# Where TensorE transposes the next pass's inputs in a one-group expert pass

### What is the reference?

```python
def expert_block(args):
    xblk, e = args
    h = xblk @ w1[e] + b1[e]
    return clamped_swiglu(h) @ w2[e] + b2[e]
out = jnp.zeros((N, D), jnp.float32).at[tok_buf].add(yb.astype(jnp.float32) * gate_buf[:, None])
```

### What does the change do?

In one-group passes the wait for the gathered rows and the 8 transposes stand between the two column halves of slot 9, no longer ahead of slot 8. Two-group passes keep their order.

```diff
-                    pe.wait_ge(xg_in, p32 + 64)
-                    for g in range(2):
-                        pe.wait_ge(combined[g], halves[g] + 2)
-                    transpose_x(0, next_x_bank(groups))
+                    def next_x():
+                        pe.wait_ge(xg_in, p32 + 64)
+                        for g in range(2):
+                            pe.wait_ge(combined[g], halves[g] + 2)
+                        transpose_x(0, next_x_bank(groups))
+
+                    if len(groups) == 2:
+                        next_x()
                     down(8, 0)
                     if len(groups) == 2:
                         down(9, 0)
...
                         down(8, 1)
                         transpose_act(2)
                         down(9, 0)
+                        next_x()
                         down(9, 1)
                         transpose_act(3)
```

### What did one profiled run look like?

One profiled execution on the slowest core, in us unless ns is written; L12 is line 12 of the kernel. 1 busy time (PEld: TensorE's weight loads), 2 busy tenths in 40 slices (PEclk: granted clock), 3 DMA queues, 4 the chain that ended last, 5 costly groups with the idle time before them and its releaser, 6 DMA issues.

```text
span 2249.3 us, 34974 instructions
## 1 busy us (share of the span) xinstructions
PE 2150.5 (96%) x11356; PEld 1677.8 (75%) x11357; DVE 1440.6 (64%) x2241; ACT 1140.9 (51%) x1580; POOL 221.5 (10%) x207
## 2 busy tenths in 40 slices
PE   6999988996799999999999999999999999999997
PEld 4443776444579977887797988887779888897895
DVE  3342574446676578768767676768886667667665
ACT  3241353113465467556646555556765455555555
POOL 2000200004100111010101010100100110101001
PEclk9999998997799999999999999999999999999999
DMA  7000402001796669968959595868997668658556
GB/s 259 1 0 19 160 1 75 28 28 48 269 341 235 215 219 356 338 207 317 367 211 314 189 325 180 308 202 311 355 348 288 192 203 293 196 182 316 191 189 220
DMA packets 203286, 477.90 MB, mean 212 GB/s; under 512 B 14775, under 2 KB 20983, under 8 KB 203184
## 3 DMA queue, kind: packets, MB, share of 16 engines
q1 hardware_dynamic: 185758, 438.21, 53.6%
q0 software_dynamic: 17424, 39.17, 7.3%
q10 hardware_dynamic: 66, 0.02, 0.0%
HBM read 468.99 MB, written 32.11 MB: 223 GB/s over the span
## 4 chain that ended last, share of the span: by engine, by line
PE 81%; DMA 8%; issue 3%; DVE 3%; ACT 2%; POOLq 1%; POOL 0%; ACTq 0%; SPq 0%; DVEq 0%
PE ps L1196 17%; PE ps L1197 17%; PE ps L1198 17%; PE ps L949 7%; PE ps L1309 6%; PE ps L1103 5%; DMA out<-y,idx_cur 4%; DMA xg<-token_rows,idx_next 3%; PE ps L1190 2%; PE ps L1054 1%; PE ps L1022 1%; PE ps L1239 1%; PE ps L1259 1%; PE ps L1122 1%; PE ps L945 1%
## 5 line engine op out<-in xcount | busy, mean ns | idle before, releaser
L816 ACT ACTIVATE w_hi<-ring 128x1024 fp32r<-128x1024 f32 x692 | 745.2, 1124 | 466.1 <-PE ps L1198 392.1
L1724 DVE TENSOR_TENSOR w_lo<-ring,w_hi 128x1024 fp32r<-128x1024 f32 x692 | 816.3, 1219 | 209.4 <-ACT w_hi L816 209.3
L1196 PE MATMUL ps<-xT,w_hi 128*128 128x256 f32 x1248 | 354.2, 284 | 0.0
L1198 PE MATMUL ps<-xT,w_lo 128*128 128x256 f32 x1248 | 353.1, 283 | 0.0
L1197 PE MATMUL ps<-xT,w_hi 128*128 128x256 f32 x1248 | 353.1, 283 | 0.0
L1196 PE MATMUL ps<-w_hi,xT 128*128 128x512 f32 x816 | 321.1, 393 | 11.6 <-issue 8.0
L1197 PE MATMUL ps<-w_lo,xT 128*128 128x512 f32 x816 | 320.1, 392 | 0.0
L1198 PE MATMUL ps<-w_hi,xT 128*128 128x512 f32 x816 | 319.4, 391 | 0.0
L1197 PEld LDWEIGHTS ps<-xT,w_hi 128*128 128x128 f32 x1248 | 239.4, 192 | 0.5
L1196 PEld LDWEIGHTS ps<-xT,w_hi 128*128 128x128 f32 x1248 | 239.4, 192 | 0.5
L1198 PEld LDWEIGHTS ps<-xT,w_lo 128*128 128x128 f32 x1248 | 239.4, 192 | 0.0
(11 more groups left out here) (284 smaller groups left out, 2455.6 us busy)
## 6 DMA issues: line engine op xcount, KB each, us to landing
ring<-in_w SPq DMA_DIRECT2D x390, 1024.0 KB, 7.2
xh<-in_x SPq DMA_DIRECT2D x4, 2048.0 KB, 15.9
work<-in_w_out SPq DMA_DIRECT2D x1, 4096.0 KB, 12.8
token_rows<-uT POOLq DMA_DIRECT2D x8, 512.0 KB, 2.9
out<-xh SPq DMA_DIRECT2D x8, 512.0 KB, 4.5
work<-in_w_in SPq DMA_DIRECT2D x2, 1536.0 KB, 18.2
uT<-in_w_mem_kv SPq DMA_DIRECT2D x1, 2048.0 KB, 14.1
ring<-in_w_in SPq DMA_DIRECT2D x1, 1536.0 KB, 17.5
```

What stands on the lines that cost most here:

```text
L816: act_e.activation(hi, raw, ACT.Copy).then_inc(hi_ready, counted(h, whole))
L1196: pe.matmul(acc, hi, whi, start=first, stop=False, skip_group_check=shared)
L1198: return pe.matmul(acc, lo, whi, start=False, stop=last, skip_group_check=shared)
L1724: return dve.tensor_tensor(lo, x, hi.bitcast(F32), ALU.subtract)
```

### How fast was the old version?

| what | before |
|---|---|
| time, median of 3 runs | 2258.93 us |
| time of the profiled execution | 2251.01 us |
| its span, first to last instruction | 2249.3 us |
| mean granted TensorE clock | 0.979 |
| TensorE (PE) busy | 2150.5 us, 96% |
| VectorE (DVE) busy | 1440.6 us, 64% |
| ScalarE (ACT) busy | 1140.9 us, 51% |
| GpSimd (POOL) busy | 221.5 us, 10% |
| chain that ended last: PE, DMA | 81%, 8% |
| of it: scatter into `out`, gather of `xg` | 4%, 3% |
| matmuls from the ring, L1309 (16 in a one-group pass) | 304, 592 ns each |
| transposes of the next inputs, L1190 | 368, 49.1 us busy |

### Faster or slower?

Run time went down by 0.53%.

| | before | after |
|---|---|---|
| median of 5 runs each, one chip | 2255.95 us (2254.59 to 2258.97) | 2244.15 us (2242.33 to 2246.63) |
| ratio | | 0.9947, 95% interval 0.9935 to 0.9959 |
| span of the profiled execution | 2249.3 us | 2244.9 us |
| mean granted clock in it | 0.979 | 0.977 |
| PE busy | 2150.5 us | 2150.8 us |

The change is faster by 0.53%, 11.8 us of the medians. The profiled executions lie only 4.4 us apart.

What follows compares the result with a forecast made beforehand. The prediction took TensorE to bound the kernel in the expert loop. From 2258.93 us it took about 5 us of waits for gathered rows, about 2254 us, and predicted 2253.8 us, range 2249 to 2258.5.

Steps and rivals of the forecast that it cites:

- The wait is real, and some 5 us of work ahead of it outlast it: One-group passes: moving the transposes roughly 5 us later, three times the longest wait, should let the gather land in every pass.
- About 5 us for the ten waits: Gathered-row waits before the transposes: 9.1 us in 10, less some 0.4 us each hidden by the running matmul, about 5 us.
- The sum, 2258.93 - 5, about 2254 us: Whole kernel: the time before less the ten corrected waits, just at the 0.2% mark; 2253.8 us was predicted.
- the reference point: Whole kernel: 2258.93 us, the time before the change from which the forecast subtracted its gain.
- The work that comes forward is ready, and nothing behind waits longer: Slot 8 and slot 9's first half have their activations ready; readers of transposed rows come after the last activation quarter anyway.
- The gather keeps its place in the pass, and the gain is not given back: The gather hangs on its own pass's scatter and indices, so it should keep its place and the gain should stay.
- The rival, that cutting slot 9 costs restarts of half a microsecond a pass: Between slot 9's halves: restarts or a longer later wait, 9.5 us over 19 passes, 2263.5 us; slower by over 0.2%: 0.07.

### Why was the prediction right in its mechanism and wrong in its size?

The main cause of the measured gain: before, TensorE stood in front of the second layer until the second of two gathers had landed, in 7 to 10 of 19 one-group passes, and this lengthened the passes by 7 us (6.95 in one profile, 6.8 in another). The change puts some 5 us of ready work ahead of that wait. With the wait alone put back at its old place and the transposes left in the new one, the kernel took 2255.07 us against 2254.75 of before (ratio 1.0003, 0.9989 to 1.0016): the gain is that wait, to within 2.5 us.

Why the gather was late, from the trace of before around the longest such wait (chain: start, length, what):

```profile
1655.24 9.54 DMA out<-y,idx_cur
...
1666.72 0.20 POOL idx_cur L565
...
1668.34 0.36 POOL xg L542
```

The scatter of the pass before takes 9.54 us, then the indices are copied, then the first gather is issued at 1668.34 and the second, 1.4 us later, at 1669.77; it lands 8.82 us after that, where the quickest took 3.0, and TensorE's transposes begin at 1678.64. Both counted up one semaphore, and TensorE waited for both, but it transposes only the first group. The first gather had landed by then. For these two gathers the trace has:

```profile
DMA to landing us min/median/max: 7.7/8.3/8.8
```

The 8.8 us are the second's, so the first was in 7.7 us behind its issue, at 1676.05, and the wait of 1.64 us began only at 1676.99. In all ten waits of this trace the first gather was in at least 0.76 us before the wait began. The second gather brings many more bytes where the next pass has two groups: 8 of the 10 waits in this profile and all 7 in a second one of the same kernel stood in passes ahead of such a pass. The other two waits, each costing 0.3 us, stood ahead of one-group passes, where the second gather landed 1.2 and 1.5 us behind the first. The DMA view shows the difference in bytes (queue of the gathers from 1666 to 1680 us, ahead of a two-group pass: packets, MB, share of the engines; then from 1628 to 1641, ahead of a one-group pass):

```profile
q0 software_dynamic: 288, 0.85, 15.6%
```

```profile
q0 software_dynamic: 288, 0.37, 8.1%
```

With a semaphore for each gather, and everything else where it was, the kernel took 2246.59 us against 2256.70, and the waits were gone. So the prediction had the wait right but not what it was for: the rows that TensorE needed were there.

Point by point:

- The wait is real, and some 5 us of work ahead of it outlast it: right, no such wait is left. With only half of slot 8 ahead of it, 1.7 us, the kernel already took 2246.07 us, ratio 0.9960; one wait was left.
- About 5 us for the ten waits, 9.1 us in all on the weight loads: too small, and this is the step that failed. The prediction took 0.4 us off each wait as hidden behind the matmul still running, from the starts of the transposes alone: 38.66 us from one to the next against 37.44 undisturbed, 1.22 us for a wait of 1.6. But the transposes behind that wait took 1.09 us on the chain where the others took 0.87; the rows of that chain said so. The whole pass was 1.40 us longer, only 0.2 us less than the wait, and so it was in all ten passes (0.17 to 0.24 us). 9.1 us less ten times 0.2 is 7, as measured.
- The sum, 2258.93 - 5, about 2254 us, and the range from 2249 to 2258.5: wrong, the time was 2244.15. Of the 9.8 us between them, 2 are that term and 3.0 the reference point, which was taken as fixed: 2258.93 us was the median of three runs, and the median of five was 2255.95. The other 4.8 us are the part of the 11.8 us that lies beyond the 7. The kernel before took 2249.05 to 2260.37 us in the executions with a recorded clock, whose mean granted clock lay between 0.980 and 0.973, and at the same clock the two kernels differ by 7 to 9 us. The first five executions of the changed kernel had 0.977 to 0.979; a second set at 0.976 in the mean took 2249.65 us, ratio 0.9966. The profiled execution of before, 2251.01 us, 8 us below the median beside it, had announced that spread. That all of the 4.8 us was clock can't be shown, as the clocks of before in the first comparison were not recorded.
- The work that comes forward is ready, and nothing behind waits longer: right, but for waits of 0.2 us that lengthened no pass. In the same pass of the changed kernel, the low part of the second quarter of the activations ended at 1673.56, slot 9 began at 1677.10; the wait for the transposed inputs at the next pass's start is 5.7 us in 13 times, as before (5.6).
- The gather keeps its place in the pass, and the gain is not given back: right. In that pass the first gather was issued 12.09 us behind the pass's mark before and 11.35 after, and two-group passes kept 63.88 us.
- The rival, that cutting slot 9 costs restarts of half a microsecond a pass: it did not come. A pass without a wait took 37.44 us before and 37.45 after.

### What carries over to other kernels?

Where an engine that is nearly always busy waits for a late transfer, ready work put ahead of the wait can hide it, and the work need only be about as long as the longest wait: here 1.7 us of it left one wait of 1.0 us where the kernel before had 7 to 10 waits. But first ask what the wait counts: here one semaphore counted two gathers, the reader needed one, and a semaphore of its own brought as much (0.9961) as the move in the same comparison (0.9966). The Trainium skill (DMA: Bandwidth & Descriptors, Why a DMA increments its semaphore by 16 and not by 1) asks for one semaphore for each slot in flight and not one for the stream, so that nobody reads too early. No run here shows such an early read; here a semaphore for each gather saved time, since TensorE no longer waited for rows that it did not read.

### What did the runs show of the hardware?

A short wait ahead of TensorE cost most of its length, and how much differed by its place. At the old place each of ten waits of the weight loads, of 0.3 to 1.64 us, lengthened its pass by about 0.2 us less than it lasted. Between the halves of slot 8 a wait of 1.0 us cost 0.4. Ahead of slot 7, 2.95 us before the old place, four waits of 1.25 to 3.71 us cost their whole length, to within 0.03 us. What makes the difference was not tested.

Clock can come on top. With wait and transposes ahead of slot 7 the waits grew by 45.7 us and the time by 66. In twelve of those passes the granted clock fell to half for a while, and they were longer by 1.4 to 2.7 us more than their wait. The length of the wait does not tell which passes: one of 3.71 us kept full clock, one of 2.43 us did not. Around the longest wait there, 5.27 us, the granted clock was 1.00 before, 0.50 from 655 to 661 us, and 1.00 again from 662, its levels of 2.4 and 1.2 GHz. The Trainium skill (TensorE: Matmul & The Clock Gate, Part 1) names these two states and calls the lower one the idle or cold one; this trace agrees, as the lower one was there before that wait ended at 656.35 us.

Executions of one kernel lay further apart than the 7 us of the wait, and the mean granted clock went with it: of ten executions of the unchanged kernel one took 2250.15 us at clock 0.980 and one 2260.12 at 0.973, with the same waits for the gather (8.3 us on the weight loads in the profile at 0.973, 9.1 in the one at 0.979). To see a change of 7 us in 2250 took many executions, or the lengths of passes in two traces, which repeated within 0.1 us where neither a wait nor the half clock fell in.

The gather's landing took from 3.0 to 8.8 us from issue in the trace of before. Around one of the slowest, from 1666 to 1680 us, the DMA engines were busy all the time, mostly with the ring's weights (4.81 of 5.66 MB), at a mean of 405 GB/s.
